# Splitting the second unit of the output projection in a decoder layer on eight cores

## The chip, the cores and the metric

The kernel runs on one Trainium2 chip, on all 8 cores. The metric is the device time of the slowest core, in microseconds. Every core runs the same program on 128 of the 1024 tokens; the cores don't talk to each other.

## The reference, cut to what matters

One decoder layer: two token mixers side by side, merged by gates, an output projection, a LayerNorm, an MLP and a second LayerNorm, all in float32. What the change touches is the middle:

```python
y_a = o_a.reshape(B, S, NSA_Q) @ w_branch_a
y_b = o_b.reshape(B, S, SWA_Q) @ w_branch_b
merged = jax.nn.sigmoid(gate_a) * y_a + jax.nn.sigmoid(gate_b) * y_b
mix = merged @ w_out                                   # (1024, 1024) weights
h = layer_norm(alpha * h + mix, ln1_g, ln1_b)
ff = jnp.square(jax.nn.relu(h @ w_up)) @ w_down        # 1024 -> 4096 -> 1024
h = layer_norm(alpha * h + ff, ln2_g, ln2_b)
```

## The kernel before

Weights come in units of 1 MB (`UNITS`), 128 partitions x 2048 float32. SyncE loads them in order through 13 places of a ring (`RAW_RING`). A product of two float32 matrices is made on TensorE in one of two ways.

- In three products (`product`, L1275): each operand is cut into a high part of a reduced float32 (type `F32R`) and a low part, which is the rest. High times high, high times low, and low times high are added up in PSUM. For weights, ScalarE writes the high part (`split_half`, L731) into a ring of eight places (`HI_RING`), and VectorE subtracts it from the raw weights and writes the low part over them (`split_half`, L967), each in two halves of 128x1024. Every unit but two is treated so (`SPLIT`).
- Plain (`WHOLE`): the raw float32 weights and the raw float32 stationary tile go straight into a matmul. This is done for `out0` and `out1`, the first half of the output projection's weights.

`w_out` is held in four units, `out0` to `out3`, each with two row tiles of 128x1024. The stationary operand is `merged`, 128 tokens x 1024 columns, turned by TensorE in two halves of four tiles (`turn_merged`, L1567). Turned tiles 0 to 3 belong to `out0` and `out1`, tiles 4 to 7 to `out2` and `out3`.

Each engine has its own order of instructions, fixed when the program is written, and waits on semaphores. Around the change the orders are:

- TensorE: branch products, `turn_merged(0)` in their last part, two more branch products, then output tiles 0 and 1 (`out_product`, L1589, plain), `turn_merged(1)`, tiles 2 and 3 (plain), tiles 4 to 7 in three products, for each of three column parts (`SUM_PARTS`: 512, 256 and 256 columns) in turn. Then two warm-up matmuls (L1623) on tiles nobody needs, and for each quarter of `h` two transposes (`turn_normed`, L1617) and its share of the first product of the MLP, `up(0)` (`first_product`, L1636 and L1641).
- ScalarE: a table load for the square root, high parts of `out2`, a copy of turned tiles 0 to 3 as float32 (`turned`, L900), high parts of `out3`, a copy of turned tiles 4 to 7 as high parts (`turned_hi`), high parts of `up0`, `up1`, `up2`. Then the LayerNorm's square root and the copies of `h`'s turned quarters (L914), `up3`, `down0` and so on.
- VectorE: `merge(0)` (L1171, L1174: gate the branch, add the other side), low parts of `out2`, `merge(1)`, low parts of `out3`, low part of turned tiles 4 to 7 (L1181), low parts of `up0` and `up1`, and then `moments` (L1197 to L1204), which adds the residual to each column part of the sum as soon as TensorE has finished it and collects its statistics. Behind it `centre` (L1209), `shift` (L1220) and `normed_low` (L1225) by quarters, with two halves of `up2` between the last ones. Then the low parts of `up3`, `down0`, `down1` and the low part of the first hidden tiles (`hidden_low`, L1245), for which `down(0)` (L1689) waits on TensorE.

A place in the high ring is free once the unit that held it has been used up, which TensorE tells by counting `unit_done`; units are counted in their order. Numbers such as L967 are lines of the kernel before. The ring's rule picks for each unit the usable place whose last holder is oldest. For a place whose region was first used by something else, the fourth number of its entry says how far `unit_done` must have counted:

```python
HI_RING = (... + [(at, U["up0"], LAST, U["out0"]) for at in (123, 139)])
if HI_BEFORE[n] is not None:
    act.wait_ge(unit_done, HI_BEFORE[n] + 1)
elif done_before:
    act.wait_ge(unit_done, done_before)
```

Of the kernel before, what the change touches and what calls it, by code (L numbers as in the profile page):

```python
# [23 lines left out]
ALU = mybir.AluOpType  # L24
# [3 lines left out]
P = 128  # L28
# [75 lines left out]
            + [(107, U["out1"], LAST), (115, U["out2"], LAST), (QUERIES_AT, U["out3"], LAST)]  # L104
            + [(TURNS_AT + 16 * i, U["up3"], LAST) for i in range(2)] + [(177, U["up3"], LAST)])
HI_RING = ([(43 + 8 * i, 0, LAST, 0) for i in range(3)] + [(169 + 8 * i, 0, U["q3"], 0) for i in range(2)]
           + [(186, LATE + 2, LAST, LATE)] + [(at, U["up0"], LAST, U["out0"]) for at in (123, 139)])


WHOLE = [n for n, (name, _, _) in enumerate(UNITS) if name in ("out0", "out1")]  # L110
SPLIT = [n for n in range(len(UNITS)) if n not in WHOLE]


# [170 lines left out]
def layer(nc, x_t, x_own, key_token, query_token, weights, cmp_w2, cmp_pos, sinks, ln, out):  # L284
# [3 lines left out]
    def sb(name, at, shape, dt=F32):  # L288

        return nc.alloc_sbuf_tensor_at(name, shape, dt, offset=base + int(at * 1024))  # L290
# [88 lines left out]
    merged = sb("merged", 131, [P, D_MODEL])  # L379
    final = sb("final", 131, [P, D_MODEL])  # L380
    side_b = sb("side_b", 135, [P, D_MODEL])
    turned = sb("turned", 165, [P, KT, P])
    turned_hi = sb("turned_hi", 165, [P, KT, P], F32R)
    turned_lo = sb("turned_lo", 169, [P, KT, P], F32R)
    h = sb("h", 173, [P, D_MODEL])
# [122 lines left out]
    def sum_part(i):  # L508
        return ps[:, SUM_BANK[i], 0:SUM_PARTS[i].stop - SUM_PARTS[i].start]
# [21 lines left out]
    def hi_of(n):  # L531
        return unit(w_hi, HI_SLOT, n)

    def lo_of(n):
        return unit(w_lo, RAW_SLOT, n)
# [181 lines left out]
    def _(act):  # L717
        def split(n):

            for half in range(2):  # L720
                split_half(n, half)
# [172 lines left out]
                split_half(*BESIDE[n])  # L894
        act.wait_ge(exp_warm, 1)
        act.activation(warm[:, :], eps[:, :], ACT.Sqrt).then_inc(sqrt_warm, 1)
        split(U["out2"])
        for half, to in enumerate((turned, turned_hi)):
            act.wait_ge(merged_turned, half + 1)
            act.activation(to[:, half * HT:(half + 1) * HT, :],  # L900
                           ps[:, MT_BANK + half, :].rearrange("p (t q) -> p t q", t=HT), ACT.Copy).then_inc(mt_ready, 1)
            if half == 0:
                split(U["out3"])
        for name in ("up0", "up1", "up2"):
            split(U[name])

# [51 lines left out]
    def _(dve):  # L958
        def split(n):

            for half in range(2):
                split_half(n, half)
# [204 lines left out]
        def merge(half):  # L1167
            dve.wait_ge(sig_ready, 2)
            branch_done(1, half)
            cols = halves[half]  # L1170
            dve.tensor_tensor(merged[:, cols], sig[:, D_MODEL + half * HALF:D_MODEL + (half + 1) * HALF],  # L1171
                              ps[:, Y_BANK[1] + half, :], ALU.mult).then_inc(gated, 1)
            dve.wait_ge(gated, 2 + half + 1)
            dve.tensor_tensor(merged[:, cols], merged[:, cols], side_b[:, cols], ALU.add).then_inc(merged_ready, 1)  # L1174

        merge(0)
        split(U["out2"])
        merge(1)
        split(U["out3"])
        dve.wait_ge(mt_ready, 2)  # L1180
        dve.tensor_tensor(turned_lo[:, HT:KT, :], ps[:, MT_BANK + 1, :].rearrange("p (t q) -> p t q", t=HT),  # L1181
                          turned_hi[:, HT:KT, :], ALU.subtract).then_inc(mt_lo_ready, 1)
        for name in ("up0", "up1"):
            split(U[name])

# [84 lines left out]
    def _(pe):  # L1270
# [7 lines left out]
        def weights_ready(n, t):  # L1278

            half, rest = divmod(t, UNITS[n][1] // 2)  # L1280
            if rest == 0:
                pe.wait_ge(w_lo_ready, low_parts(n, half))
# [278 lines left out]
        def turn_merged(half):  # L1561
            pe.wait_ge(merged_ready, half + 1)
            if half == 0:
                pe.wait_ge(pt_lo_ready, BLOCKS)
            for j in range(HT):
                at = half * HALF + j * P
                done = pe.transpose(ps[:, MT_BANK + half, j * P:(j + 1) * P], merged[:, at:at + P], ident[:, :])  # L1567
            done.then_inc(merged_turned, 1)
# [20 lines left out]
                done = pe.matmul(sum_part(i), turned[:, k, :], raw_of(n)[:, t, SUM_PARTS[i]], start=k == 0, stop=False)  # L1589
            return done  # L1590

        for k in range(HT):
            if k == 0:
                pe.wait_ge(mt_ready, 1)
            done = out_product(k, range(len(SUM_PARTS)))
            if k % 2 == 1:
                done.then_inc(unit_done, 1)
            if k == 1:
                turn_merged(1)
        pe.wait_ge(mt_lo_ready, 1)  # L1600
        for i, cols in enumerate(SUM_PARTS):
            for k in range(HT, KT):
                n, t = U["out0"] + k // 2, k % 2
                weights_ready(n, t)
                done = product([sum_part(i)], turned_hi[:, k, :], turned_lo[:, k, :], [hi_of(n)[:, t, cols]],
                               [lo_of(n)[:, t, cols]], False, k == KT - 1)
                if i == len(SUM_PARTS) - 1 and k % 2 == 1:
                    done.then_inc(unit_done, 1)
            if i < len(SUM_PARTS) - 1:
                done.then_inc(sum_part_done, 1)  # L1610
# [9 lines left out]

        pe.wait_ge(gated, 4)
        for _ in range(2):
            pe.matmul(ps[:, UP_BANK[1], :], turned[:, 0, :], turned[:, 0:HT, :].rearrange("p t q -> p (t q)"),  # L1623
                      start=True, stop=True)
        turn_normed(0)

# [166 lines left out]
```

## Time and profile before

| | us |
|---|---|
| median of 3 runs | 303.26 (303.13 to 303.33) |
| the profiled execution's own time | 302.99 |
| span of its slowest core (core 7) | 301.2 |
| spans of the 8 cores | 297.8 to 301.2 |
| TensorE busy | 286.7 (95%) |
| VectorE busy | 254.8 (85%) |
| ScalarE busy | 215.1 (71%) |
| GpSimd busy | 45.6 (15%) |

The profile is of one execution, on its slowest core. The span goes from the first to the last instruction of that core; the execution's own time has 1.8 us more around it. Engines are PE (TensorE matmuls), PEld (its weight loads), DVE (VectorE), ACT (ScalarE), POOL (GpSimd) and SPq (SyncE's queue). An engine's busy time is an average over the span and doesn't tell which engine a given stretch waits for; the chain of waits and the order of time do. Instructions on one engine overlap a little, so that what an instruction costs the next is its distance from start to start, and not its duration.

### The profile page before, as it was taken

To read this page: it belongs to the slowest core of one execution; us is meant where nothing else is said; L and a number is where in the kernel's file an instruction comes from. 1 tells how busy PE (TensorE), PEld (TensorE's weight loads), DVE (VectorE), ACT (ScalarE), POOL (GpSimd) and SP (SyncE) were. 2 spreads that over 40 slices of the span, in tenths; PEclk is the share of its full clock that TensorE was granted. 3 is DMA by queue.
4 is the path that set the end of the run, shared out by engine and by line. 5 is a ranking of instruction groups with operands and counts; after the bars stand their busy time and mean duration, and the time that the engine had idled before them with its cause. 6 is when DMAs were issued, how large, how long until landed. Compare 5 with 4: busy or idle time off the path is not lost.

```text
span 301.2 us, 4162 instructions; the slowest of 8 cores (297.8 to 301.2 us)
## 1 busy us (share of the span) xinstructions
PE 286.7 (95%) x1478; PEld 236.5 (79%) x1478; DVE 254.8 (85%) x377; ACT 215.1 (71%) x333; POOL 45.6 (15%) x55
## 2 busy tenths in 40 slices
PE   8879999999999999899999999989999999999990
PEld 3458889999998887688888776757788888888880
DVE  2378999997986789999996999899989889889495
ACT  3376559556679598979799993818968879879520
POOL 4003000054011410893353000000000000000000
PEclk9979999999999999999999999999999999999997
DMA  6998489325783078403746999999999999999001
GB/s 192 263 336 283 153 320 317 134 70 196 223 282 139 0 257 302 143 0 141 261 157 222 293 330 339 343 344 346 345 338 307 322 338 344 348 329 347 2 2 70
DMA packets 14949, 71.37 MB, mean 237 GB/s; under 512 B 1424, under 2 KB 1696, under 8 KB 8528
## 3 DMA queue, kind: packets, MB, share of 16 engines
q1 hardware_dynamic: 14480, 70.23, 68.9%
q0 software_dynamic: 304, 0.74, 1.1%
q8 instruction: 12, 0.20, 0.3%
q10 hardware_dynamic: 144, 0.13, 0.1%
q14 instruction: 9, 0.07, 0.1%
HBM read 70.57 MB, written 0.52 MB: 236 GB/s over the span
## 4 chain that ended last, share of the span: by engine, by line
PE 78%; DVE 13%; DMA 4%; ACT 1%; issue 1%; SPq 1%; POOL 1%; DVEq 0%
PE ps L1275 44%; PE ps L1689 13%; PE ps L1323 6%; DVE w_lo L967 4%; DMA x_raw<-x_t 4%; PE ps L1476 3%; PE ps L1463 3%; PE ps L1448 2%; PE ps L1589 2%; DVE pt_lo L1110 2%; DVE p_wc L1094 2%; PE ps L1670 1%; DVE k_slc L975 1%; PE ps L1439 1%; ACT k_slc L738 1%
## 5 line engine op out<-in xcount | busy, mean ns | idle before, releaser
L967 DVE TENSOR_TENSOR w_lo<-w_raw,w_hi 128x1024 fp32r<-128x1024 f32 (+3 forms) x126 | 138.3, 1143 | 12.4 <-ACT w_hi L731 11.7
L731 ACT ACTIVATE w_hi<-w_raw 128x1024 fp32r<-128x1024 f32 (+3 forms) x126 | 117.2, 984 | 14.1 <-DMA w_raw<-w_q 8.0
L1275 PE MATMUL ps<-w_hi,turned_hi 128*128 128x512 f32 (+1 forms) x68 | 26.5, 390 | 0.0
L1275 PE MATMUL ps<-w_hi,turned_lo 128*128 128x512 f32 (+1 forms) x68 | 25.7, 379 | 0.0
L1275 PE MATMUL ps<-w_lo,turned_hi 128*128 128x512 f32 (+1 forms) x68 | 25.7, 377 | 0.0
L1110 DVE TENSOR_TENSOR pt_lo<-ps,pt_hi 128x512 fp32r<-128x512 f32 (+1 forms) x32 | 21.2, 685 | 2.8 <-ACT pt_hi L831 2.6
L831 ACT ACTIVATE pt_hi<-ps 128x512 fp32r<-128x512 f32 (+1 forms) x32 | 18.1, 595 | 1.9 <-PE ps L1463 1.7
L1275 PE MATMUL ps<-w_hi,xh 128*128 128x256 f32 (+3 forms) x56 | 18.6, 333 | 0.0
L1275 PE MATMUL ps<-w_hi,xl 128*128 128x256 f32 (+3 forms) x56 | 18.5, 331 | 0.0
L1275 PE MATMUL ps<-w_lo,xh 128*128 128x256 f32 (+3 forms) x56 | 18.5, 330 | 0.0
L1689 PE MATMUL ps<-w_hi,u_hi 128*128 128x512 f32 x56 | 17.5, 393 | 0.6 <-DVE u_lo L1245 0.6
L1018 DVE TENSOR_TENSOR xl<-x_raw,xh 128x1024 fp32r<-128x1024 f32 (+1 forms) x9 | 10.0, 1107 | 9.2 <-ACT xh L767 9.1
L1689 PE MATMUL ps<-w_lo,u_hi 128*128 128x512 f32 x56 | 17.3, 390 | 0.0
L1689 PE MATMUL ps<-w_hi,u_lo 128*128 128x512 f32 x56 | 17.2, 389 | 0.0
L708 POOL TENSOR_SCALAR p_wc<-p_wc,row_s,gate 128x640 f32<-128x640 f32 (+1 forms) x16 | 15.8, 1001 | 6.1 <-DVE row_s L1105 6.1
L767 ACT ACTIVATE xh<-x_raw 128x1024 fp32r<-128x1024 f32 (+1 forms) x9 | 8.7, 965 | 9.1 <-DMA x_raw<-x_t 9.0
L1275 PE MATMUL ps<-xh,w_hi 128*128 128x320 f32 (+3 forms) x48 | 14.9, 336 | 0.0
L1275 PE MATMUL ps<-xh,w_lo 128*128 128x320 f32 (+3 forms) x48 | 14.8, 336 | 0.0
L1275 PE MATMUL ps<-xl,w_hi 128*128 128x320 f32 (+3 forms) x48 | 14.8, 336 | 0.0
L1275 PEld LDWEIGHTS ps<-w_hi,turned_lo 128*128 128x128 f32 x68 | 12.8, 188 | 2.5
L1275 PEld LDWEIGHTS ps<-w_lo,turned_hi 128*128 128x128 f32 x68 | 12.8, 189 | 2.2
L1275 PEld LDWEIGHTS ps<-w_hi,turned_hi 128*128 128x128 f32 x68 | 12.8, 188 | 2.2
(207 smaller groups left out, 665.6 us busy)
## 6 DMA issues: line engine op xcount, KB each, us to landing
w_raw<-w_up SPq DMA_DIRECT2D x16, 1024.0 KB, 20.0
w_raw<-w_down SPq DMA_DIRECT2D x16, 1024.0 KB, 21.3
w_raw<-w_gate SPq DMA_DIRECT2D x8, 1024.0 KB, 7.3
w_raw<-w_q SPq DMA_DIRECT2D x4, 1024.0 KB, 6.2
w_raw<-w_cmp_w SPq DMA_DIRECT2D x4, 1024.0 KB, 7.2
w_raw<-w_branch SPq DMA_DIRECT2D x4, 1024.0 KB, 5.4
w_raw<-w_out SPq DMA_DIRECT2D x4, 1024.0 KB, 13.8
x_raw<-x_t SPq DMA_DIRECT2D x7, 512.0 KB, 13.5
```

Source lines behind the costliest of these rows:

```text
L708: pool.tensor_scalar(row, row, row_s[:, c:c + 1], 1.0 if what == "swa" else gate[:, column:column + 1], ALU.mult, ALU.mult).then_inc(probs ...
L731: act.activation(hi_of(n)[:, tiles], unit(w_raw, RAW_SLOT, n)[:, tiles], ACT.Copy).then_inc(w_hi_ready, 1)
L767: act.activation(xh[:, k, cols], x_raw[:, k, cols], ACT.Copy).then_inc(xh_ready, 1)
L831: act.activation(pt_hi[t % PT_RING][0:rows, :, :], ps[0:rows, T_BANKS[t % 2], :].rearrange("p (r q) -> p r q", r=R), ACT.Copy).then_inc(pt ...
L967: dve.tensor_tensor(lo_of(n)[:, tiles], unit(w_raw, RAW_SLOT, n)[:, tiles], hi_of(n)[:, tiles], ALU.subtract).then_inc(w_lo_ready, 1)
L1018: dve.tensor_tensor(xl[:, k, cols], x_raw[:, k, cols], xh[:, k, cols], ALU.subtract).then_inc(xl_ready, 1)
L1110: dve.tensor_tensor(pt_lo[t % PT_RING][0:rows, :, :], ps[0:rows, T_BANKS[t % 2], :].rearrange("p (r q) -> p r q", r=R), pt_hi[t % PT_RING] ...
L1275: done = pe.matmul(to, stat, moving[columns], start=first and n == 0, stop=last and n == 2)
L1323: done = pe.matmul(to, (hi_of if hi_w else lo_of)(n)[:, t, columns], (xh if hi_x else xl)[:, k, c], start=k == 0 and hi_w and hi_x, stop=k ...
L1463: done = pe.transpose(ps[0:rows, T_BANKS[t % 2], r * P:(r + 1) * P], probs(u)[:, r, at:at + rows], ident[:, :])
L1476: done = pe.matmul(ps[:, OUT_BANK, :], value_block(u, i)[0:rows], pt[t % PT_RING][0:rows, :, :].rearrange("p r q -> p (r q)"), start=first ...
L1689: done = pe.matmul(ps[:, SUM_BANK[half], :], stat[:, f, :], down_columns(part, n, t, cols), start=j == 0 and f == 0 and i == 0, stop=half ...
```

## The change

`out1` is no longer plain. It gets a high part from ScalarE, in the ring's last place, which it may take once `branch2` is counted, and a low part from VectorE. Turned tiles 2 and 3 are copied as high parts and get a low part on VectorE. Tiles 0 and 1 stay plain, in a buffer of their own. ScalarE and VectorE take `out1` first, ahead of `out2`; ScalarE's copies of turned tiles come behind it, and VectorE's `merge(1)` comes behind the low parts of `out1` and of tiles 2 and 3. TensorE multiplies tiles 2 and 3 in three products. The warm-up matmuls read another tile.

```diff
--- before.py
+++ after.py
@@ -104,10 +104,10 @@
             + [(107, U["out1"], LAST), (115, U["out2"], LAST), (QUERIES_AT, U["out3"], LAST)]
             + [(TURNS_AT + 16 * i, U["up3"], LAST) for i in range(2)] + [(177, U["up3"], LAST)])
 HI_RING = ([(43 + 8 * i, 0, LAST, 0) for i in range(3)] + [(169 + 8 * i, 0, U["q3"], 0) for i in range(2)]
-           + [(186, LATE + 2, LAST, LATE)] + [(at, U["up0"], LAST, U["out0"]) for at in (123, 139)])
-
-
-WHOLE = [n for n, (name, _, _) in enumerate(UNITS) if name in ("out0", "out1")]
+           + [(186, LATE + 2, LAST, LATE)] + [(123, U["up0"], LAST, U["out0"]), (139, U["out1"], LAST, U["branch2"] + 1)])
+
+
+WHOLE = [n for n, (name, _, _) in enumerate(UNITS) if name == "out0"]
 SPLIT = [n for n in range(len(UNITS)) if n not in WHOLE]
 
 
@@ -379,7 +379,7 @@
     merged = sb("merged", 131, [P, D_MODEL])
     final = sb("final", 131, [P, D_MODEL])
     side_b = sb("side_b", 135, [P, D_MODEL])
-    turned = sb("turned", 165, [P, KT, P])
+    turned = sb("turned", 1.6875, [P, 2, P])
     turned_hi = sb("turned_hi", 165, [P, KT, P], F32R)
     turned_lo = sb("turned_lo", 169, [P, KT, P], F32R)
     h = sb("h", 173, [P, D_MODEL])
@@ -894,13 +894,18 @@
                 split_half(*BESIDE[n])
         act.wait_ge(exp_warm, 1)
         act.activation(warm[:, :], eps[:, :], ACT.Sqrt).then_inc(sqrt_warm, 1)
+        def merged_out(to, half, tiles):
+            act.wait_ge(merged_turned, half + 1)
+            found = ps[:, MT_BANK + half, :].rearrange("p (t q) -> p t q", t=HT)
+            act.activation(to[:, half * HT + tiles.start:half * HT + tiles.stop, :], found[:, tiles, :],
+                           ACT.Copy).then_inc(mt_ready, 1)
+
+        split(U["out1"])
+        merged_out(turned, 0, slice(0, 2))
+        merged_out(turned_hi, 0, slice(2, HT))
         split(U["out2"])
-        for half, to in enumerate((turned, turned_hi)):
-            act.wait_ge(merged_turned, half + 1)
-            act.activation(to[:, half * HT:(half + 1) * HT, :],
-                           ps[:, MT_BANK + half, :].rearrange("p (t q) -> p t q", t=HT), ACT.Copy).then_inc(mt_ready, 1)
-            if half == 0:
-                split(U["out3"])
+        merged_out(turned_hi, 1, slice(0, HT))
+        split(U["out3"])
         for name in ("up0", "up1", "up2"):
             split(U[name])
 
@@ -1173,13 +1178,19 @@
             dve.wait_ge(gated, 2 + half + 1)
             dve.tensor_tensor(merged[:, cols], merged[:, cols], side_b[:, cols], ALU.add).then_inc(merged_ready, 1)
 
+        def merged_low(half, tiles, copies):
+            dve.wait_ge(mt_ready, copies)
+            to = slice(half * HT + tiles.start, half * HT + tiles.stop)
+            found = ps[:, MT_BANK + half, :].rearrange("p (t q) -> p t q", t=HT)
+            dve.tensor_tensor(turned_lo[:, to, :], found[:, tiles, :], turned_hi[:, to, :], ALU.subtract).then_inc(mt_lo_ready, 1)
+
         merge(0)
+        split(U["out1"])
+        merged_low(0, slice(2, HT), 2)
+        merge(1)
         split(U["out2"])
-        merge(1)
+        merged_low(1, slice(0, HT), 3)
         split(U["out3"])
-        dve.wait_ge(mt_ready, 2)
-        dve.tensor_tensor(turned_lo[:, HT:KT, :], ps[:, MT_BANK + 1, :].rearrange("p (t q) -> p t q", t=HT),
-                          turned_hi[:, HT:KT, :], ALU.subtract).then_inc(mt_lo_ready, 1)
         for name in ("up0", "up1"):
             split(U[name])
 
@@ -1589,15 +1600,20 @@
                 done = pe.matmul(sum_part(i), turned[:, k, :], raw_of(n)[:, t, SUM_PARTS[i]], start=k == 0, stop=False)
             return done
 
-        for k in range(HT):
-            if k == 0:
-                pe.wait_ge(mt_ready, 1)
+        pe.wait_ge(mt_ready, 1)
+        for k in range(2):
             done = out_product(k, range(len(SUM_PARTS)))
-            if k % 2 == 1:
-                done.then_inc(unit_done, 1)
-            if k == 1:
-                turn_merged(1)
+        done.then_inc(unit_done, 1)
+        turn_merged(1)
         pe.wait_ge(mt_lo_ready, 1)
+        for k in range(2, HT):
+            n, t = U["out1"], k - 2
+            weights_ready(n, t)
+            done = product([sum_part(i) for i in range(len(SUM_PARTS))], turned_hi[:, k, :], turned_lo[:, k, :],
+                           [hi_of(n)[:, t, cols] for cols in SUM_PARTS], [lo_of(n)[:, t, cols] for cols in SUM_PARTS],
+                           False, False)
+        done.then_inc(unit_done, 1)
+        pe.wait_ge(mt_lo_ready, 2)
         for i, cols in enumerate(SUM_PARTS):
             for k in range(HT, KT):
                 n, t = U["out0"] + k // 2, k % 2
@@ -1620,7 +1636,7 @@
 
         pe.wait_ge(gated, 4)
         for _ in range(2):
-            pe.matmul(ps[:, UP_BANK[1], :], turned[:, 0, :], turned[:, 0:HT, :].rearrange("p t q -> p (t q)"),
+            pe.matmul(ps[:, UP_BANK[1], :], turned[:, 0, :], side_b[:, 0:HALF],
                       start=True, stop=True)
         turn_normed(0)
```

## Rows read from the trace of the kernel before

**Rows 1.** The page, part 1: busy time, share and instructions of each engine.
```profile
PE 286.7 (95%) x1478; PEld 236.5 (79%) x1478; DVE 254.8 (85%) x377; ACT 215.1 (71%) x333; POOL 45.6 (15%) x55
```

**Rows 2.** Chain of waits in order of time: start, us, what.
```profile
184.55 3.44 PE ps L1589 x12
...
191.87 5.66 PE ps L1275 x36
...
205.50 7.94 DVE w_lo L967 x7
...
214.09 5.76 PE ps L1689 x24
...
288.52 5.60 PE ps L1275 x36
```

**Rows 3.** VectorE in order of time: start, us, line, tiles [idle before, releaser].
```profile
182.37 2.35 DVE L967 TENSOR_TENSOR w_lo<-w_raw,w_hi 128x1024 fp32r<-128x1024 f32 x2
184.66 0.69 DVE L1171 TENSOR_TENSOR merged<-sig,ps 128x512 f32<-128x512 f32 x1
...
185.99 2.35 DVE L967 TENSOR_TENSOR w_lo<-w_raw,w_hi 128x1024 fp32r<-128x1024 f32 x2
189.09 0.69 DVE L1181 TENSOR_TENSOR turned_lo<-ps,turned_hi 128x512 fp32r<-128x512 f32 x1 [0.75 <-ACT turned_hi L900]
190.04 4.63 DVE L967 TENSOR_TENSOR w_lo<-w_raw,w_hi 128x1024 fp32r<-128x1024 f32 x4 [0.26 <-ACT w_hi L731]
195.12 0.69 DVE L1197 SCALAR_TENSOR_TENSOR h<-xres,ps 128x512 f32<-128x512 f32 x1 [0.45 <-PE ps L1275]
...
197.55 0.42 DVE L1197 SCALAR_TENSOR_TENSOR h<-xres,ps 128x256 f32<-128x256 f32 x1 [0.17 <-PE ps L1275]
...
200.80 0.42 DVE L1225 TENSOR_TENSOR turned_lo<-ps,turned_hi 128x256 fp32r<-128x256 f32 x1
```

**Rows 4.** ScalarE in order of time.
```profile
179.12 1.99 ACT L731 ACTIVATE w_hi<-w_raw 128x1024 fp32r<-128x1024 f32 x2
183.20 0.60 ACT L900 ACTIVATE turned<-ps 128x512 f32<-128x512 f32 x1 [2.09 <-PE ps L1567]
...
188.96 5.79 ACT L731 ACTIVATE w_hi<-w_raw 128x1024 fp32r<-128x1024 f32 x6
...
200.38 0.38 ACT L914 ACTIVATE turned_hi<-ps 128x256 fp32r<-128x256 f32 x1 [1.32 <-PE ps L1617]
```

**Rows 5.** TensorE in order of time.
```profile
16.73 0.70 PE L1323 MATMUL ps<-xh,w_hi 128*128 128x512 f32 x2 [2.35 <-ACT xh L767]
...
181.91 0.39 PE L1275 MATMUL ps<-w_hi,o_lo_nsa 128*128 128x512 f32 x1
...
184.39 3.60 PE L1589 MATMUL ps<-w_raw,turned 128*128 128x512 f32 x12
...
197.35 1.88 PE L1623 MATMUL ps<-turned 128*128 128x512 f32 x4
199.91 0.44 PE L1617 MATMUL ps<-ident,h 128*128 128x128 f32 x2 [0.67 <-DVE h L1220]
200.98 0.41 PE L1617 MATMUL ps<-ident,h 128*128 128x128 f32 x2 [0.64 <-DVE h L1220]
...
204.24 0.38 PE L1617 MATMUL ps<-ident,h 128*128 128x128 f32 x2
```

**Rows 6.** Stages, core 7: busy PE, PEld, DVE, ACT, POOL; clock; DMA share, GB/s.
```profile
17.00:21.20 4.20, 4.20 (x12) 3.01 (x11) 3.93 (x5) 3.20 (x5) 0.00 (x0) 0.59 0.99 327
```

**Rows 7.** Stages at the end: core 3's two, then core 2's two.
```profile
285.00:294.00 9.00, 8.24 (x48) 7.11 (x46) 7.79 (x13) 2.43 (x3) 0.00 (x0) 1.00 0.01 2
294.00:297.00 3.00, 0.00 (x0) 0.00 (x0) 2.78 (x7) 0.29 (x1) 0.00 (x0) 0.71 0.01 3
...
285.00:294.00 9.00, 6.04 (x38) 5.29 (x37) 7.65 (x15) 0.50 (x2) 0.00 (x0) 1.00 0.01 2
294.00:297.00 3.00, 0.00 (x0) 0.00 (x0) 1.32 (x2) 0.00 (x0) 0.00 (x0) 0.88 0.47 166
```

## The prediction, made before the result was known

> **What bounds the kernel now.** I read the shares of busy time first [rows 1]: TensorE 95%, VectorE 85%, ScalarE 71%. That makes TensorE the bound on average, and would make a cut in TensorE's work a gain. The change touches only 180 to 200 us, so next I read the chain of waits there [rows 2]. It runs on TensorE through the output products, then leaves it: after the last product VectorE carries the chain through the LayerNorm, then with seven low parts of weights (7.94 us) and the low part of the first hidden tiles, until `down(0)` starts on TensorE at 214.09. From there to the last product, which begins at 288.52, the chain stays on TensorE without a wait. So whatever moves the start at 214.09 moves the end by as much, and 190 to 214 us is VectorE's stretch.
>
> VectorE's order of time [rows 3] shows how full it is. From the end of `merge(0)` at 182.4 to the last part of the sum at 197.55 it stands idle four times: 0.75, 0.26, 0.45 and 0.17 us, 1.63 us together. The first part of `moments` starts at 195.12, just behind the low parts of `up0` and `up1`. The last starts at 197.55, when TensorE has finished. ScalarE [rows 4] has much more room: from 188.96 it makes six high parts in 5.79 us, and then waits for the LayerNorm.
>
> **What TensorE saves.** One turned tile (1024 columns) costs 3.44/2 = 1.72 us in plain float32 and 5.66/4 = 1.415 us in three products [rows 2]. Two tiles change form: 2 x 0.305 = 0.6 us less.
>
> **What ScalarE does to the start.** Before, it made the high part of `out2` from 179.12, while the last branch products ran; `out1` had none. Now `out1` comes first, and its place in the high ring is free only when `unit_done` has counted `branch2`. That product begins at 181.91 and takes 0.39 [rows 5], so it ends at 182.30. ScalarE stands still until then with everything behind it: the copies of the turned tiles, `out2`, `out3`, `up0` to `up2`. Two halves at 1.0 us each (a pair is 1.99) end at 183.4 and 184.35. The copy of two tiles is 128x256, the 0.38 us form [rows 4], and ends at 184.7, where the 128x512 copy ended at 183.8. TensorE began the first output product at 184.39 to 184.55, just behind the branch products; it now waits 0.3 us. Of its 0.6 us, 0.3 is left: two tiles to 188.1, transposes to 188.6, two tiles in three products to 191.4, the last four (5.66) to 197.1 instead of 197.5.
>
> **What VectorE gets.** Its first low part of `out1` can't start at 182.37 [rows 3] but at 183.45, behind the high part: a new wait of 1.1 us, in front of everything VectorE has left. I follow its order with durations from start to start:
> - two halves of `out1`: 184.66 - 182.37 = 2.29, to 185.75;
> - low part of two turned tiles, 128x256, 0.4: 186.1 (its copy is ready at 185.1);
> - `merge(1)`, 185.99 - 184.66 = 1.33: 187.4 (TensorE asks for it at 188.1, so 0.7 us of slack);
> - `out2`, 2.29: 189.7. Low part of the second half, 0.65: 190.4. Its copy, 188.6 to 189.2, isn't late, and TensorE wants it at 191.4;
> - `out3`, 2.29: 192.7. Its first half, at 191.5, is wanted by TensorE near 192.9;
> - `up0` and `up1`, four halves, 4.6: 197.25. ScalarE's high parts run ahead (0.95 each from 189.2).
>
> So `moments` starts at 197.25, not 195.12. Its parts up to the last take 197.55 - 195.12 - 0.17 = 2.26 us, so the last part starts at 199.5 where it started at 197.55: 2.0 us late. The ledger says the same: 2.29 + 0.4 + 1.1 added, 1.63 of idle time used up, 2.1 to 2.2. I take 2.0. TensorE's 0.3 us ends in front of this and is worth nothing: the sum is ready at 197.1 and VectorE comes at 199.5.
>
> Bounds of this term: the ACT wait is the least certain. Without it the ledger gives 2.69 - 1.63 = 1.1; if ScalarE's release costs 0.3 more, and the copies then hold up VectorE, 2.5.
>
> **What hides the rest.** The ring for high parts gives `up1`, `up2` and `up3` other places; their holders (`branch2`, `branch3`, `out1`) are done by 191.4, before ScalarE comes to `up3` after the LayerNorm. The unit released by `out0` goes back to SyncE's queue at 188.1 instead of 187.8, that of `out1` at 191.4 instead of 191.9; no weight of this stretch hangs on either. GpSimd has nothing. The warm-up products read another tile at the same count.
>
> **What TensorE's clock does.** This is the second term. Before, TensorE ran its warm-up products from 197.35 for 1.88 us, stood 0.67 us, turned the first quarter at 199.91 and stood 0.64 us until 200.98 [rows 5]; the clock stayed at 2.4 GHz. Now the warm-up ends at 199.0 (197.1 + 1.9) and the first quarter comes at 201.9: 2.9 us idle, 0.44 of transposes, 0.64 idle, so 4.0 us with hardly any work. What such a gap does is seen at the start of this same core: it stood 2.35 us before 16.73 [rows 5], and from 17.00 to 21.20 the mean clock was 0.59 [rows 6]. At half clock (1.2 GHz) that is 4.2 x 0.41/0.5 = 3.44 us, and in it half the work is lost, 1.72 us. The ends of the cores show when it falls. Core 3 stops at 285 + 8.24 = 293.24 and has 0.71 in 294 to 297, so it fell 1.74 us before 297, 2.0 us after the stop; core 2 stops at 291.04 and shows 0.88: 5.2 us after [rows 7]. The same two rows of the other cores give 2.2, 2.3, 3.7, 3.9 and 4.3. Within 4.0 us of the stop five of these seven had fallen. I expect a fall between 201 and 204, so 3.44 us of half clock in the products of `up(0)`. It costs from 0.7 us (an early fall spends its time in the gap) to 1.7 (a later one lies in products whole). I take 1.5, as the slowest core counts.
>
> It reaches the end. The transposes of quarter 3 (204.24 before) stand on TensorE behind the products of quarters 0 and 1, ScalarE's copy behind them, and VectorE's `normed_low(3)` behind that. Behind this stand the seven low parts from 205.41 on and `u_lo`. If TensorE is 1.5 us late there, so is the whole of VectorE's chain, and `down(0)`.
>
> The Trainium skill, page "TensorE: Matmul & The Clock Gate", section "HAM oscillation — how this bites in real kernels", tells of a loop in which every wait for data put the clock back to half rate, so that each burst began slow. By that rule the end is 3.5 us later, by a reading of the trace in which short gaps are harmless (0.67 and 0.64 here) only 2.0. The gap of 2.35 us in [rows 5] agrees with the rule.
>
> **The sum.** 2.0 + 1.5 = 3.5 us. The profiled execution took 302.99 us (span 301.2, 1.8 around it): 306.5. It lies 0.27 under the median of 303.26, so 306.8 for the median.
>
> **The rivals.**
> - *No fall of the clock.* The two gaps before cost nothing, and cores 1, 2 and others held 2.4 GHz for 4 us and more after their last product. Then only VectorE's lateness counts: 303.26 + 2.0 = 305.3. Against it: the fall after 2.35 us. Chance 0.25.
> - *ScalarE isn't held.* If `out1`'s high part is made as early as `out2`'s was (179.12), VectorE's new wait goes, the gap for TensorE is 1.9 us, and the end is later by 1.1: 304.4. Against it: the order of `unit_done`, which counts `branch2` at 182.3. Chance 0.05.
> - *TensorE is the bound after all (the other side).* Its place is the last part of the sum, where VectorE's arrival and TensorE's finish meet. If VectorE arrives before 197.1, the shorter products decide, and the end comes 0.3 us earlier, at most 0.6: 302.7 to 303.0. That needs VectorE's added 2.7 us of low parts and 1.1 us of wait to fit in 1.63 us of idle time, so it needs parts at under half their measured price; the shares of [rows 1] speak for it, [rows 3] against. The Trainium skill, page "FP8 and Floating Point Precision", section "TensorE Precision Notes", counts four passes for true float32; against three that would be a gain of 0.43 a tile and an end of the sum at 196.9 instead of 197.1. The rows give 0.305. Chance 0.05.
> - *More is lost.* The clock falls and in addition the copies hold VectorE (2.5 + 1.7): 307.5 or more. Chance 0.1.
>
> **How the numbers follow.** Forecast (both terms) 0.55, the rivals 0.25, 0.05, 0.05, 0.1. The forecast's own range is 305.9 (2.0 + 0.7) to 307.3. The range for all takes in the rival without the fall and leaves out the two small ones: 305.0 to 307.6. What a measurement of this kernel can tell from no change is 0.2%, 0.6 us. Faster by more than that is only the far end of the TensorE rival, 0.02; within it the rest of that rival and a little more, 0.04; slower 0.94.
>
> **What would show it.** After: ScalarE's first high part of `out1` at 182.3 to 182.4; `h` part 0 on VectorE at 197.2, without a wait for TensorE; the last part near 199.5; an idle time of about 2.9 us before the first transposes of `h`; a granted clock under 1.00 in 201 to 208 on most cores, and matmuls of 128x512 there at twice their spacing; `down(0)` near 217.6 on the slowest core. Wrong would be: a wait for TensorE's sum on VectorE as long as before (then the first term falls), or a clock of 1.00 throughout with `down(0)` at 216.1 (then the second does).

## The result: 4.6 us slower, and a clock term that the forecast had too small

The changed kernel took 307.87 us (306.47 to 309.79, 4 runs), the kernel before 303.26 in the same measurement: ratio 1.0159, interval 1.0103 to 1.0214. Single executions of several kernels, the kernel before too (one of its four here, 336.62 us), show a much lower mean clock on some pairs of cores and take 3 to 12% longer; the ratios leave them out, except where every execution of a kernel shows it. The forecast was 306.8, with a range of 305.0 to 307.6. The direction was right, and so were the two terms in kind (VectorE's lateness and a fall of the clock); the range was left by 0.3 us, because the fall was priced too low. The lines are from the page of the changed kernel, its head, part 1 and the clock line of part 2, for core 3, its slowest:

```profile
span 306.1 us, 4183 instructions; the slowest of 8 cores (301.1 to 306.1 us)
...
PE 288.5 (94%) x1484; PEld 237.5 (78%) x1484; DVE 257.4 (84%) x380; ACT 217.2 (71%) x336; POOL 45.8 (15%) x55
...
PEclk9999999999999999999999999968999999999998
```

TensorE is busy for longer (288.5 us against 286.7, [rows 1]) with less to do, and two slices near 200 us show a lower clock. VectorE of core 3 in order of time, as in [rows 3]:

```profile
182.04 0.69 DVE L1179 TENSOR_TENSOR merged<-merged,side_b 128x512 f32<-128x512 f32 x1
183.76 2.36 DVE L972 TENSOR_TENSOR w_lo<-w_raw,w_hi 128x1024 fp32r<-128x1024 f32 x2 [1.03 <-ACT w_hi L731]
...
191.07 6.90 DVE L972 TENSOR_TENSOR w_lo<-w_raw,w_hi 128x1024 fp32r<-128x1024 f32 x6 [0.25 <-ACT w_hi L731]
197.89 0.68 DVE L1208 SCALAR_TENSOR_TENSOR h<-xres,ps 128x512 f32<-128x512 f32 x1
...
200.06 0.40 DVE L1208 SCALAR_TENSOR_TENSOR h<-xres,ps 128x256 f32<-128x256 f32 x1
...
207.57 0.43 DVE L1236 TENSOR_TENSOR turned_lo<-ps,turned_hi 128x256 fp32r<-128x256 f32 x1 [1.31 <-ACT turned_hi L919]
...
209.99 0.42 DVE L1236 TENSOR_TENSOR turned_lo<-ps,turned_hi 128x256 fp32r<-128x256 f32 x1 [0.86 <-ACT turned_hi L919]
...
218.27 0.68 DVE L1256 TENSOR_TENSOR u_lo<-ps,u_hi 128x512 fp32r<-128x512 f32 x1
```

The new wait for the high part of `out1` is the 1.03 in the second line. The parts of `h` at 197.89 and 200.06 have no releaser: VectorE comes later than TensorE's sum, where it waited 0.45 and 0.17 before. The waits of 1.31 and 0.86 are new: there VectorE waits for turned quarters of `h`, through ScalarE, from a slow TensorE:

```profile
185.34 3.68 PE L1600 MATMUL ps<-w_raw,turned 128*128 128x512 f32 x12 [0.51 <-ACT turned L900]
...
197.74 1.88 PE L1639 MATMUL ps<-side_b,turned 128*128 128x512 f32 x4
202.40 0.69 PE L1633 MATMUL ps<-ident,h 128*128 128x128 f32 x2 [2.78 <-DVE h L1231]
...
204.35 0.63 PE L1652 MATMUL ps<-w_lo,turned_hi 128*128 128x512 f32 x1
204.78 0.63 PE L1652 MATMUL ps<-w_hi,turned_hi 128*128 128x512 f32 x1
...
209.84 0.40 PE L1652 MATMUL ps<-w_hi,turned_hi 128*128 128x512 f32 x1
...
219.01 0.74 PE L1705 MATMUL ps<-w_hi,u_hi 128*128 128x512 f32 x2 [0.65 <-DVE u_lo L1256]
```

Behind the idle 2.78 us the products stand 0.43 us apart, and from 209 on 0.23. `down(0)` starts at 219.01, where core 7 before had 214.09 [rows 2]: 4.9 us, and the spans differ by 306.1 - 301.2 = 4.9. Everything happens ahead of `down(0)`, as forecast.

To compare cores I take two distances. D1 goes from the second instruction of `merge(0)` to the last part of `h` on VectorE: before 197.55 - 181.76 = 15.79 (its first row stands below), after 200.06 - 182.04 = 18.02. D2 goes from there to `down(0)`: 16.54 on every core before.

```profile
181.76 0.69 DVE L1174 TENSOR_TENSOR merged<-merged,side_b 128x512 f32<-128x512 f32 x1
```

After, D2 depends on how long the clock was at half (from the granted clock of stages, as worked out in the prediction), and that length goes with when the clock fell:

| core, changed kernel | clock fell, against the first transposes of `h` | half clock, us | D2, us |
|---|---|---|---|
| 4 | not at all | 0 | 16.52 |
| 6 | at their start | 3.4 | 17.59 |
| 0, 1, 2, 7 | 0.9 to 1.9 us behind | 3.4 | 18.03 to 18.10 |
| 3 | 0.5 us ahead | 6.8 | 18.95 |
| 5 | 0.2 us ahead | 6.8 | 19.08 |

So on core 3 the 4.9 us are 2.2 in D1, 2.4 in D2, and 0.3 by which its `merge(0)` stood later than core 7's. Core 3's stages (columns as in [rows 6]); 1.00, 0.66, 0.50, 0.71 and 1.00 give 3 x 0.34/0.5 + 3 + 3 x 0.29/0.5 = 6.8 us:

```profile
199.00:201.00 2.00, 0.62 (x2) 0.00 (x0) 1.90 (x7) 0.00 (x0) 0.00 (x0) 1.00 0.94 328
201.00:204.00 3.00, 1.21 (x5) 0.85 (x6) 2.61 (x8) 0.68 (x2) 0.00 (x0) 0.66 1.01 350
204.00:207.00 3.00, 3.00 (x10) 2.32 (x10) 2.05 (x5) 0.38 (x1) 0.00 (x0) 0.50 1.00 355
207.00:210.00 3.00, 3.00 (x12) 2.39 (x12) 1.57 (x3) 0.81 (x3) 0.00 (x0) 0.71 1.01 339
210.00:214.00 4.00, 4.00 (x20) 3.28 (x19) 4.00 (x5) 4.00 (x5) 0.00 (x0) 1.00 1.01 330
```

Cores 5 and 6 show the two lengths side by side: their first transposes, then their stages, core 5 ahead of core 6. On core 5 the clock fell at 201 - 2 x 0.22/0.5 = 200.1, in the gap, and came back near 207. On core 6 it fell at 201 - 2 x 0.16/0.5 = 200.4, as the transposes started, and was back by 204.

```profile
200.35 0.69 PE L1633 MATMUL ps<-ident,h 128*128 128x128 f32 x2 [2.78 <-DVE h L1231]
200.38 0.69 PE L1633 MATMUL ps<-ident,h 128*128 128x128 f32 x2 [2.78 <-DVE h L1231]
...
199.00:201.00 2.00, 0.65 (x2) 0.29 (x2) 1.82 (x6) 0.29 (x1) 0.00 (x0) 0.78 0.99 340
201.00:204.00 3.00, 2.61 (x8) 2.14 (x8) 2.58 (x7) 0.77 (x2) 0.00 (x0) 0.50 0.98 322
204.00:207.00 3.00, 3.00 (x10) 2.31 (x9) 1.69 (x3) 0.38 (x1) 0.00 (x0) 0.51 1.01 360
...
199.00:201.00 2.00, 0.62 (x2) 0.29 (x2) 1.82 (x6) 0.29 (x1) 0.00 (x0) 0.84 0.89 344
201.00:204.00 3.00, 2.62 (x9) 2.15 (x9) 2.58 (x7) 0.77 (x2) 0.00 (x0) 0.54 1.03 350
204.00:207.00 3.00, 3.00 (x17) 2.44 (x16) 2.20 (x5) 1.20 (x3) 0.00 (x0) 1.00 1.02 333
```

### The profile page after: what moved, and what is told of

The parts are those of the page before. It is cut to its first block, busy times and chain, and to the rows that moved or that the text cites. A ratio compares the mean times of both kernels' runs of the same rounds, so it can differ in the third digit from the quotient of the medians.

```text
span 306.1 us, 4183 instructions; the slowest of 8 cores (301.1 to 306.1 us)
## 1 busy us (share of the span) xinstructions
PE 288.5 (94%) x1484; PEld 237.5 (78%) x1484; DVE 257.4 (84%) x380; ACT 217.2 (71%) x336; POOL 45.8 (15%) x55
## 4 chain that ended last, share of the span: by engine, by line
PE 62%; DVE 24%; DMA 6%; ACT 4%; issue 2%; POOL 1%; SPq 0%; ACTq 0%; DVEq 0%
PE ps L1286 31%; PE ps L1705 13%; DVE w_lo L972 9%; DMA w_raw<-w_q 4%; PE ps L1334 3%; PE ps L1487 3%; DVE cx_raw L1008 3%; PE ps L1474 3%; ACT w_hi L731 3%; DMA x_raw<-x_t 2%; PE ps L1459 2%; DVE pt_lo L1115 2%; DVE p_wc L1099 2%; DVE cx_lo L1014 1%; PE ps L1600 1%
## 5 line engine op out<-in xcount | busy, mean ns | idle before, releaser
L972 DVE TENSOR_TENSOR w_lo<-w_raw,w_hi 128x1024 fp32r<-128x1024 f32 (+3 forms) x128 | 140.6, 1147 | 13.2 <-ACT w_hi L731 12.4
L731 ACT ACTIVATE w_hi<-w_raw 128x1024 fp32r<-128x1024 f32 (+3 forms) x128 | 119.0, 986 | 14.5 <-DMA w_raw<-w_q 5.7
L1286 PE MATMUL ps<-w_hi,turned_hi 128*128 128x512 f32 (+1 forms) x74 | 27.7, 383 | 0.0
L1286 PE MATMUL ps<-w_hi,turned_lo 128*128 128x512 f32 (+1 forms) x74 | 27.0, 374 | 0.0
L1286 PE MATMUL ps<-w_lo,turned_hi 128*128 128x512 f32 (+1 forms) x74 | 27.0, 373 | 0.0
L1115 DVE TENSOR_TENSOR pt_lo<-ps,pt_hi 128x512 fp32r<-128x512 f32 (+1 forms) x32 | 21.2, 685 | 2.8 <-ACT pt_hi L831 2.6
L831 ACT ACTIVATE pt_hi<-ps 128x512 fp32r<-128x512 f32 (+1 forms) x32 | 18.1, 595 | 1.9 <-PE ps L1474 1.7
L1286 PEld LDWEIGHTS ps<-w_hi,turned_lo 128*128 128x128 f32 x74 | 13.8, 188 | 2.5
L1286 PEld LDWEIGHTS ps<-w_lo,turned_hi 128*128 128x128 f32 x74 | 13.8, 189 | 2.3
L1286 PEld LDWEIGHTS ps<-w_hi,turned_hi 128*128 128x128 f32 x74 | 13.8, 189 | 2.2
```

What stands on the lines that cost most here:

```text
L731: act.activation(hi_of(n)[:, tiles], unit(w_raw, RAW_SLOT, n)[:, tiles], ACT.Copy).then_inc(w_hi_ready, 1)
L831: act.activation(pt_hi[t % PT_RING][0:rows, :, :], ps[0:rows, T_BANKS[t % 2], :].rearrange("p (r q) -> p r q", r=R), ACT.Copy).then_inc(pt ...
L972: dve.tensor_tensor(lo_of(n)[:, tiles], unit(w_raw, RAW_SLOT, n)[:, tiles], hi_of(n)[:, tiles], ALU.subtract).then_inc(w_lo_ready, 1)
L1115: dve.tensor_tensor(pt_lo[t % PT_RING][0:rows, :, :], ps[0:rows, T_BANKS[t % 2], :].rearrange("p (r q) -> p r q", r=R), pt_hi[t % PT_RING] ...
L1286: done = pe.matmul(to, stat, moving[columns], start=first and n == 0, stop=last and n == 2)
```

## The experiments

Theory A: two terms, VectorE's lateness (D1) and the clock's fall in the gap (D2). Theory B: all of it is lateness. The first four kernels ran on one chip. Ratios are to the kernel before on the same chip.

**Five warm-up matmuls** in the changed kernel.

```diff
-        for _ in range(2):
+        for _ in range(5):
             pe.matmul(ps[:, UP_BANK[1], :], turned[:, 0, :], side_b[:, 0:HALF],
```

> The changed kernel, with five warm-up matmuls behind the output product in place of two. They cover the 2.78 us in which TensorE waits for the first quarter of h. Theory A (two terms: VectorE is 2.2 us late, and the clock falls in the gap): no core shows a fall between 195 and 210 us, the distance from the last part of h on VectorE to down(0) is 16.5 us on every core (16.54 before, 18.95 on core 3 of the changed kernel), and the time is 303.3 + 2.2 = 305.5 us. Theory B (all of the 4.6 us is VectorE's and ScalarE's lateness, the clock is a bystander): the time stays at 307.9.

Measured: 305.46 us, ratio 1.0076 (1.0053 to 1.0098). D2 is 16.52 on all cores, D1 still 18.03. Stages and warm-ups of core 5, then what TensorE did there:

```profile
199.00:201.00 2.00, 2.00 (x6) 0.76 (x4) 1.86 (x6) 0.30 (x1) 0.00 (x0) 1.00 1.01 340
201.00:204.00 3.00, 2.11 (x11) 1.26 (x10) 2.75 (x9) 0.77 (x2) 0.00 (x0) 1.00 0.96 322
```

```profile
197.01 4.45 PE L1639 MATMUL ps<-side_b,turned 128*128 128x512 f32 x10
201.72 0.44 PE L1633 MATMUL ps<-ident,h 128*128 128x128 f32 x2 [0.25 <-DVE h L1231]
```

Three matmuls that compute nothing bring back about half of the loss. Theory B is refuted. What is left, 0.76% or 2.3 us, is D1's 2.2.

**The kernel before without warm-ups**: the clock's term alone.

```diff
-        for _ in range(2):
+        for _ in range(0):
             pe.matmul(ps[:, UP_BANK[1], :], turned[:, 0, :], ...
```

> The kernel before, without its two warm-up matmuls. VectorE and ScalarE have nothing to do with it; TensorE stands idle about 2.6 us before the first transposes of h. Theory A: the clock falls on most cores, down(0) is later there by 1.1 to 2.6 us, the time is 304.5 to 305.9 us. Theory B: 303.3 us, as no order of work on VectorE changes.

Measured: 304.19 us, 1.0049 (1.0023 to 1.0074). All eight cores fell, each for 3.4 us; D2 is 17.8 to 18.1, D1 15.8 as before. TensorE of core 1, with the one wait that is new, then its stages:

```profile
199.77 0.41 PE L1617 MATMUL ps<-ident,h 128*128 128x128 f32 x2 [2.48 <-DVE h L1220]
```

```profile
200.00:202.00 2.00, 1.42 (x8) 1.09 (x7) 1.77 (x6) 0.77 (x2) 0.00 (x0) 0.87 1.03 344
202.00:204.00 2.00, 2.00 (x7) 1.52 (x6) 1.25 (x4) 0.17 (x1) 0.00 (x0) 0.50 0.98 340
204.00:206.00 2.00, 2.00 (x9) 1.60 (x8) 1.56 (x2) 0.21 (x1) 0.00 (x0) 0.78 0.95 324
```

So the clock's term stands without any change to VectorE's order. It is 1.5 us, near the low end of what was expected, and no core was low for 6.8 us.

**The early high part**, with five warm-ups (the entry of `HI_RING` that differs; the loop count is changed as above).

```diff
-(139, U["out1"], LAST, U["branch2"] + 1)
+(139, U["out3"], LAST, U["branch2"] + 1)
```

> The changed kernel with five warm-up matmuls, and with the places of the high ring dealt so that out1 gets a place that is free early (its start no longer waits for branch2; out3 takes the late one). ScalarE makes the high part of out1 from about 179, under the branch products. VectorE's wait of 1.03 us in front of the low part of out1 goes; but then the low part of turned tiles 4 to 7 and the high part of out3, which stand behind ScalarE's copy, come at 188.9 and later, so I expect moments only 0.8 us earlier than with the late place: 304.7 us. If ScalarE's wait were the whole of VectorE's lateness: 304.4 or less. If the wait costs nothing: as after_warm5, 305.5.

Measured: 304.67 us, 1.0047 (1.0028 to 1.0065); D1 is 17.28. The wait of 1.03 is gone, but one of 0.45 has come on VectorE (core 5), ahead of the low part of turned tiles 4 to 7:

```profile
189.00 0.69 DVE L1185 TENSOR_TENSOR turned_lo<-ps,turned_hi 128x512 fp32r<-128x512 f32 x1 [0.45 <-ACT turned_hi L900]
189.95 6.90 DVE L972 TENSOR_TENSOR w_lo<-w_raw,w_hi 128x1024 fp32r<-128x1024 f32 x6 [0.26 <-ACT w_hi L731]
```

A wait of 1.03 was worth 0.74 (18.02 - 17.28): a later wait took the rest.

**One move in the kernel before**: does VectorE's row set `down(0)`?

```diff
             split(U[f"down{2 * j}"])
+            if j == 0:
+                hidden_low(j)
             if j + 1 < FC:
                 split(U[f"down{2 * j + 1}"])
-            hidden_low(j)
+            if j > 0:
+                hidden_low(j)
```

> The kernel before, with one move on VectorE: the low part of the first hidden tiles comes ahead of the low parts of down1 and not behind them. down(0) needs down1 only in its second half. If VectorE's row of low parts sets the start of down(0), as the prediction says, then down(0) starts when TensorE is done with up(1), 0.6 us earlier, and the time is 302.7 us. If TensorE sets it, 303.3.

Measured: 302.08 us, 0.9985 (0.9972 to 0.9998). D2 is 15.7, 0.8 less. VectorE of core 3 now waits for the hidden tiles, where before it came to them without a wait:

```profile
204.96 5.76 DVE L967 TENSOR_TENSOR w_lo<-w_raw,w_hi 128x1024 fp32r<-128x1024 f32 x5
211.94 0.69 DVE L1245 TENSOR_TENSOR u_lo<-ps,u_hi 128x512 fp32r<-128x512 f32 x1 [1.21 <-ACT u_hi L934]
```

VectorE's row did set it: with one instruction of it moved, D2 is shorter on every core. In the time the gain is small, and its interval lies only just under 1.

**VectorE's row in another order**, on a second chip.

```diff
-        for name in ("up0", "up1"):
-            split(U[name])
+        split(U["up0"])
 ...
             if q:
                 normed_low(q - 1)
+            if q in (1, 2):
+                split_half(U["up1"], q - 1)
```

> The changed kernel, two warm-up matmuls as it stands, with the two low parts of up1 moved on VectorE from ahead of moments to behind the first two normed_low. VectorE then reaches moments 2.3 us earlier, ahead of TensorE's sum, and the gap in front of the first transposes shrinks from 2.78 us to about 0.7. Theory A (VectorE's whole row up to u_lo sets down(0), whatever the order within; the clock's part needs the gap): the row is as long as before, so down(0) stays 2.2 us later than in the kernel before, but no clock falls: ratio 1.007 to 1.008, as with five warm-up matmuls. Theory B (only what stands ahead of moments counts): the 2.2 us go too, ratio 1.000.

Measured: 304.15 us, 1.0059 (1.0035 to 1.0083), no fall. From `merge(0)` to `down(0)` (D1 + D2) it takes 216.23 - 181.69 = 34.54 us, and 34.55 with five warm-ups: two low parts moved from one side of the LayerNorm's start to the other change nothing. The sum over VectorE's row counts, not what stands ahead of `moments`.

**No warm-ups, and three**, in the changed kernel, on the same second chip.

> The changed kernel without warm-up matmuls: TensorE stands idle 4.6 us before the first transposes of h. Open is why two cores of the changed kernel showed 6.84 us of half clock and five 3.4. If a clock that falls before the transposes begin stays low twice as long, nearly all cores show 6.8 us here or most of it in the gap; the distance from the last part of h to down(0) is 18 to 19.1 us on all cores and the time 2.2 + 2.5 = 4.7 us over the kernel before, ratio 1.015. If the length is chance, the mix is as in the changed kernel (median 4.6, single cores anywhere from 0 to 2.5).

> The changed kernel with three warm-up matmuls: the gap before the first transposes is 1.85 us in place of 2.78, the small gaps behind them are the same. If the length of the gap decides, most cores stay at full clock and the ratio is 1.008 to 1.010; if the small gaps and the transposes count with it, some cores fall still, and the slowest core takes it to 1.012 or more.

Measured: 318.63 us (1.0547) and 317.28 us (1.0501). Both expected times were missed: on top of the fall to half, something else came, told with the last experiment. In the part before it the first reading of the length held: without warm-ups (a gap of 4.6 us) the clock fell 0.4 to 2.1 us ahead of the first transposes on all eight cores, and all were at half for 6.8 us (D2 18.2 to 19.0). With three (1.9 us) it fell behind their start on seven of eight, each time for 3.4.

**The three edits together** (early place, five warm-ups, the move).

> The changed kernel with the early high part, five warm-up matmuls, and the low part of the first hidden tiles ahead of those of down1. The three parts lie at different places, so they add: 4.6 us over the kernel before, less 2.4 (clock), less 0.8 to 0.9 (ScalarE's wait), less 0.6 to 0.8 (the move that made the kernel before faster): 0.5 to 0.9 us over the kernel before, ratio 1.002 to 1.003. If a version of the change could gain, this is it; what is left over is VectorE's two extra low parts less the idle time that they fill.

Measured: 303.45 us, 1.0051 (1.0028 to 1.0075) where 1.002 to 1.003 was expected. From `merge(0)` to `down(0)` it is 32.98 us against 32.33 before, 0.65 more, as expected. The ratio stands for 1.5 us; the other 0.9 us isn't in this stretch and is not explained, though the interval reaches down to 1.0028.

**The changed kernel again, with three relatives**, on a third chip (the last three with the edits above).

> The changed kernel as it is, beside three of its relatives on one chip. Two variants of the last call (no warm-up, three warm-up matmuls) took 317 to 319 us, with a granted clock of 0.81 from about 208 us to the end on most cores, behind the fall to half; the changed kernel itself, on another chip, took 306.5 to 309.8. Theory P (the 0.81 belongs to the chip of that call, once TensorE goes from half to full clock on many cores): the changed kernel shows it there too, 317 us, and on a chip without it 306.5 to 309.8, ratio 1.015. Theory K (it belongs to those two kernels): 1.015 on any chip.

> The kernel before without warm-up matmuls, again. It was 1.5 us slower on one chip, all cores with one fall of 3.4 us and no 0.81. Theory P: if this chip is of the kind that answers a fall with 0.81, this kernel shows it as well, 314 us or more; if not, 1.005. Theory K: 1.005 on any chip.

> Three warm-up matmuls in the changed kernel, again: a gap of 1.9 us. Theory K: 317 us again. Theory P: 317 us only on a chip of that kind; on another one fall per core at most and a ratio of 1.010 to 1.013, as seven of eight cores fell here for 3.4 us.

> Five warm-up matmuls in the changed kernel, again: no fall, so no 0.81 on either kind of chip, ratio 1.0075. If 0.81 shows here, the fall to half is not what brings it.

Measured: 306.93 us, 1.0126 (1.0084 to 1.0168); 304.04, 1.0039 (1.0021 to 1.0058); 305.69, 1.0102 (1.0066 to 1.0137); 305.37, 1.0076 (1.0049 to 1.0103). None of the four profiles shows 0.81, so theory K is refuted: three warm-ups alone don't bring it. Six of eight cores of the changed kernel fell, none for longer than 3.4 us, and here its loss is 3.7 us. With three warm-ups four of eight fell, also for 3.4 us.

**ScalarE's order or the low parts?** Both kernels have the early place, and VectorE's order follows ScalarE's. In the first no part is added or left out, and only the order takes the waits away (VectorE takes `out3` ahead of the low part of turned tiles 4 to 7; four warm-ups). The second leaves out `out1`'s low parts and multiplies its high part twice (two warm-ups). The diff shows ScalarE's order only, which both share.

```diff
         split(U["out1"])
+        split(U["out2"])
         merged_out(turned, 0, slice(0, 2))
         merged_out(turned_hi, 0, slice(2, HT))
-        split(U["out2"])
-        merged_out(turned_hi, 1, slice(0, HT))
         split(U["out3"])
+        merged_out(turned_hi, 1, slice(0, HT))
```

> The changed kernel with four warm-up matmuls, the early place for out1's high part, and on ScalarE the high parts of out1 and out2 ahead of the first copies and that of out3 ahead of the last; VectorE takes out3 ahead of the low part of turned tiles 4 to 7. No instruction is added or left out, only waits go. From the end of merge(0) at 182.4 VectorE then works without a break: 2.29 + 0.34 + 1.33 + 2.29 + 2.29 + 0.65 + 4.6 = 13.8, so moments starts at 196.2 and its last part at 198.4. The distance from the second merge instruction to the last part of h is 16.7 us (15.79 before, 18.02 in the changed kernel, 17.28 with the early place alone); ratio 1.003. If more than ScalarE's order held VectorE, it stays at 17.3 and the ratio at 1.005.

> The same order, two warm-up matmuls, and VectorE doesn't make the low parts of out1; TensorE multiplies the high part twice in place of high and low, with as many matmuls. (That part of the computation is left out.) out2's low part takes their place on VectorE. VectorE then is ahead of TensorE at the last part of the sum, and TensorE's shorter products decide: distance 15.4 to 15.6 us, ratio 0.998 to 1.000. This is what the change would be worth if the low parts cost nothing. If the low parts were not what is left of the lateness, the distance stays at 16.7 and the ratio at 1.003.

Measured: 303.21 us, 1.0019 (0.9995 to 1.0043), D1 16.38 where 16.7 was expected; and 301.46 us, 0.9959 (0.9941 to 0.9977), D1 15.18. VectorE of core 5 in the first of them, without an idle time up to `h`, then the two ends of D1 on core 4 of the second:

```profile
187.68 4.62 DVE L972 TENSOR_TENSOR w_lo<-w_raw,w_hi 128x1024 fp32r<-128x1024 f32 x4
192.22 0.68 DVE L1185 TENSOR_TENSOR turned_lo<-ps,turned_hi 128x512 fp32r<-128x512 f32 x1
192.82 4.62 DVE L972 TENSOR_TENSOR w_lo<-w_raw,w_hi 128x1024 fp32r<-128x1024 f32 x4
197.36 0.68 DVE L1208 SCALAR_TENSOR_TENSOR h<-xres,ps 128x512 f32<-128x512 f32 x1
...
182.14 0.69 DVE L1179 TENSOR_TENSOR merged<-merged,side_b 128x512 f32<-128x512 f32 x1
197.32 0.42 DVE L1207 SCALAR_TENSOR_TENSOR h<-xres,ps 128x256 f32<-128x256 f32 x1
```

Of the 2.2 us in D1, 0.74 hang on the late place and 0.9 on the order of high parts and copies (ScalarE's and VectorE's changed together); with both gone 0.6 are left over the kernel before, and without the low parts it is 0.6 below it. That is the 0.6 us which TensorE's shorter products save by the prediction's rows. Its time fell by 1.05 us, 0.4 more than D1; that rest is open.

**The changed kernel a third time**, on the same chip as these two, a fourth one.

> The changed kernel as it is, on one more chip or one of the three before. Theory P of the call before: ratio 1.012 to 1.016 with one or two falls of 3.4 us on most cores, or 1.045 with 0.81 behind them if it is the chip on which the two variants showed it. On every core the distance from the last part of h to down(0) is 16.5 us where the clock stays, 17.6 to 18.1 with 3.4 us of half clock and about 19 with 6.8.

Measured: 318.08 us, 1.0496 (1.0457 to 1.0534). Stages of core 1:

```profile
203.00:206.00 3.00, 3.00 (x11) 2.33 (x10) 1.72 (x5) 0.38 (x1) 0.00 (x0) 0.59 0.99 336
206.00:209.00 3.00, 3.00 (x16) 2.46 (x15) 2.61 (x4) 2.16 (x3) 0.00 (x0) 1.00 0.97 328
209.00:212.00 3.00, 3.00 (x15) 2.42 (x13) 3.00 (x3) 2.97 (x5) 0.00 (x0) 0.97 1.01 352
212.00:240.00 28.00, 27.84 (x112) 22.78 (x111) 23.36 (x22) 20.70 (x26) 0.00 (x0) 0.81 1.00 332
240.00:290.00 50.00, 50.00 (x198) 41.56 (x197) 39.30 (x36) 36.88 (x44) 0.00 (x0) 0.81 0.73 251
```

The half clock ends near 205.5, full clock lasts until 211.5, and then 0.81 holds to the end of the products. Cores 0, 1, 6 and 7 show it, cores 2 to 5 don't (spans 301.5 to 306.4 against 314.3 to 315.6). It is not a property of the two warm-up variants. Of the falls here, two (cores 4 and 5) came 0.6 and 0.7 us ahead of the first transposes and lasted 6.8 us.

## Why the prediction was wrong

- *The step that failed* is the price in "What TensorE's clock does": one fall of 3.44 us, so 0.7 to 1.7 us, 1.5 taken, with the early fall as the cheap one because it "spends its time in the gap". The fall came on seven of eight cores, at 200.1 to 203.1 (201 to 204 forecast). Where it came at the first transposes or behind them it lasted 3.4 us and cost 1.1 to 1.6, as priced. On cores 3 and 5 it came in the gap, lasted 6.8 us and cost 2.4 and 2.5: the early fall was the dear one. The price was read from a single fall [rows 6]. That one came at 21.2 - 3.44 = 17.8, some 1 us behind the start of the products at 16.73, so it could not show what a fall ahead of the work does. With 2.4 for the clock and 2.2 for VectorE the sum is 4.6, what was measured.
- *The range* took its upper end from that price too; its own sum, 2.0 + 1.7, gives 307.0, where 307.3 was written. On a third chip the same kernel gave 306.93, next to the forecast, as there no fall lasted longer than 3.4 us; that is luck of the chip and the execution. On a fourth it gave 318.08, which no row of the kernel before hinted at.
- *VectorE's lateness*: 2.0 forecast, 2.23 measured in D1. The wait for the high part of `out1` was 1.03 (1.1 forecast). Missed was a wait of 0.25 ahead of `out3`, whose high part stands behind ScalarE's copy; I had it run ahead.
- *What the ledger hid*: it put 2.7 us of added low parts first and the wait second. By the runs, with the order mended, only 0.6 us of D1 are left. The order of high parts and copies cost more than VectorE's added work, as idle time that could have taken the low parts was spent waiting.
- *TensorE's gain worth nothing*: right. TensorE waited 0.51 us, where 0.3 was forecast, and its finish stands in front of VectorE's.
- *The rivals*: core 4 went the way of the one without a fall (D1 18.02, D2 16.52, span 301.1), but the slowest core sets the time. What spoke for it was thinner than written: only cores 1 and 2 of the kernel before held full clock for over 4 us after their last product. "ScalarE isn't held" was priced at 1.1 us over the kernel before; the early place without a fall measured 1.4 (1.0047 on 302.79). TensorE as the bound: only with the low parts left out. "More is lost" has the measured time in its range by another way than its own: the copies held VectorE for 0.25 us only, and what came on top was the longer fall.

In the kernel before without warm-ups, 2.48 us of idle time were followed by 3.4 us at 0.50 on eight of eight cores. The Trainium skill, page "TensorE: Matmul & The Clock Gate", section "HAM oscillation — how this bites in real kernels", tells of slow bursts behind waits of about 3 to 5 us. The traces agree on the slow burst, and here a shorter wait was enough.

## What to carry to other kernels

Before moving work from the engine that is busiest on average, read which engine's row sets the next start; here VectorE's did, and 0.6 us taken from TensorE cost 2.2. An engine that comes late opens a gap on TensorE, and the gap has a price of its own: look at what fills it, and stretch the filler along with the gap. Don't take an early fall for a cheap one because the engine is idle: here it lasted twice as long. Price a clock fall on the slowest of the cores and on more than one chip, not on the one fall that a trace happens to show.

## What the hardware showed

- A fall to half clock in this stretch lasted 3.4 or 6.8 us, and the length went with its moment. In eight profiles it came on 56 cores. On the 12 where the clock fell 0.2 to 2.1 us ahead of the first transposes of `h`, it was at half for 6.8 us; on the 44 where it fell at most 0.06 us ahead of them, or behind, for 3.4. So there were 2 of 8, 0 of 8 and 2 of 8 long falls in three profiles of the same kernel (gap 2.78), 8 of 8 with a gap of 4.6, and 0 of 16 with a gap of 2.48. With a gap of 2.78 at least, which of the two a core gets varies between cores and executions; what sets the moment of the fall stays open.
- On the second and the fourth chip, granted clock 0.81 followed on whole pairs of cores 4.4 to 8.5 us after the return from half, and held to the end of the products. One core had it (7, with three warm-ups) whose own clock hadn't fallen. Every execution of the three kernels that let the clock fall there, 19 in all, took 316.5 to 319.3 us. On the same two chips the kernel before and four variants whose clock didn't fall in this stretch took 301.5 to 304.2 (medians). On the first and the third chip, and in the measurement of the result, no profile of a kernel with falls showed 0.81.
- That the fall brings it is argued from this pairing, and not shown. A mean clock of 0.81 to 0.94 on some pairs of cores also came in 1 of 19 and 3 of 23 executions of the kernel before on these two chips, a kernel whose profile shows no fall in this stretch. There is no profile of those executions, so whether it is the same thing stays open. So does why some chips answer so.
- The Trainium skill, page "TensorE: Matmul & The Clock Gate", section "Part 1: The HAM clock gate (the "warmup" mystery)", describes a limiter that takes a whole die to 13/16 of the clock some 5 to 20 us after a third core of it starts dense matmuls, and holds it. The level (0.81), a delay of some us (4.4 to 8.5, after the return) and the holding agree. The extent and the onset don't: on the fourth chip cores 0, 1, 6 and 7 had it and their neighbours 2 to 5 hadn't, and 18 of 19 and 20 of 23 executions of the kernel before, with dense products on all cores of the same chips, have a mean clock of 0.986 or more on every core.
